# Second attention of a hybrid transformer layer: the band mask moves from the scores in front of the exponential to the probabilities behind it

## The chip, the cores and the metric

The kernel runs on all 8 cores of one Trainium2 chip. Each core works alone on its own samples (one latent sample of 2048 tokens and two context prompts of 256 tokens), with the same program. The metric is the device time in microseconds of the slowest core; lower is better.

## The reference, cut to what matters

One layer: a half-step SwiGLU, two attentions side by side whose outputs are gated, merged and projected, a second half-step SwiGLU, a last norm. The change touches only the second attention on latent tokens, a windowed attention with 8 query heads on 2 key heads, one softmax over a band of 3 blocks of 128 keys, 256 context keys and one sink logit:

```python
def swa_latent(q, k, v, ck, cv, sink):
    ...
    k_band, v_band = band(k), band(v)          # own block, the one before, the one behind
    qi = np.arange(BLOCK)[:, None]
    kj = np.arange(3 * BLOCK)[None, :]
    mask = (np.abs(kj - BLOCK - qi)[None] <= SWA_WINDOW) & (key_pos >= 0) & (key_pos < n)
    band_logits = jnp.einsum('bnqkgd,bnjkd->bkgnqj', qb, k_band).astype(jnp.float32) * scale
    band_logits = jnp.where(mask, band_logits, NEG_INF)
    ctx_logits = jnp.einsum('bnqkgd,blkd->bkgnql', qb, ck).astype(jnp.float32) * scale
    p = softmax_f32(jnp.concatenate([band_logits, ctx_logits, sink_col], axis=-1))
    p_band = p[..., :3 * BLOCK].astype(v.dtype)
    p_ctx = p[..., 3 * BLOCK:3 * BLOCK + l].astype(v.dtype)
    out = (jnp.einsum('bkgnqj,bnjkd->bnqkgd', p_band, v_band)
           + jnp.einsum('bkgnql,blkd->bnqkgd', p_ctx, cv))
```

The scale is 1/8 (head size 64). No maximum is subtracted in the kernel; the exponentials are summed by a product with ones, and the sink is added to that sum.

## The kernel before, in words

`build()` first writes a list, `plan`, of all work in one order. Each engine then walks the same list, picks out what is its own, and issues it in that order; semaphores tie the engines together. So no engine can pass a waiting instruction of its own.

Both attentions run as steps. A step (`Step`) is one group of keys against up to 512 queries for a pair of heads (`c`, 0 to 3), so its scores are 128 keys by 2 x 512 in two PSUM banks. In the second attention (`br` 1) a unit is one tile of 512 queries for one pair of heads: for latent tiles t = 0 to 3 the five steps ctx, band, band, ctx, band, called c0, b0, b1, c1, b2 here, and for the prompts (t = 4) two steps. There are 4 x 5 = 20 units, and 48 band steps, of which 8 have 768 columns instead of 1024. The loop over a queue of steps writes, for index i: the scores of step i (`"S"`); the division of a unit that has ended (`"div"`); a filler where step i-3 is the first of its unit (`"pj"`: the projection of the next query tile, 8 matmuls of 512 columns, 17 in all); the product with the values of step i-3 (`"PV"`, LOOK = 3).

What the engines do for a band step, before:

- TensorE writes the scores to a slot of two PSUM banks. Three slots go round among steps and fillers, so each user waits until the slot's user three places back has been read. `step_read` says what that is: for `na` (first attention) and `band` steps the addition on VectorE (`l_full`), for the other steps the exponential on ScalarE (`p_full`).
- VectorE (L1045) reads the scores from PSUM, scales them by 1/8, adds a table and writes 32-bit numbers to `tmpn` (two buffers, `l_tile`). The table of a band step is `band`, bf16, 0 or -30000.
- ScalarE (L879) takes the exponential of `tmpn` into `sqb`, bf16 (four buffers, `p_tile`). Steps without a table skip VectorE: ScalarE (L882) takes the exponential straight from PSUM with the scale 1/8.
- TensorE (L754) multiplies `sqb` with the values and with ones, into banks 4 and 5, which collect a whole unit. At a unit's end VectorE copies both banks to `osb` (L1054, "evacuation"; the next unit's first product waits for it, `o_ev`), ScalarE takes a logarithm (L893) and an exponential (L895), GpSimd multiplies (L1162).

VectorE and GpSimd also turn each filler's result by the rotary angles: on VectorE a shuffle (L1027) and a product (L1029), both from PSUM; on GpSimd a product (L1185) and a sum (L1189). A tile of the prompts is only copied (L1020). `band` is loaded by a DMA in front of the second attention. Behind it come the merge of the two attentions (L560, L904, L1066), the output projection and the second SwiGLU.

Of the kernel before, what the change touches and what calls it, by code (L numbers as in the profile page):

```python
# [9 lines left out]
ALU = mybir.AluOpType  # L10
# [8 lines left out]
NT = 5  # L19
EPS = 1e-6  # L20
NEG = -30000.0
G = 2
NG = NF // G
LOOK = 3
# [11 lines left out]
SEG_AT = {}  # L36
# [32 lines left out]
class Step:  # L69


    def __init__(self, br, c, kind, t, n, **more):
        self.br, self.c, self.kind, self.t, self.n = br, c, kind, t, n
        self.m = more.get("m", 0)
        self.g, self.row0, self.seg = more.get("g", 0), more.get("row0", 0), more.get("seg")
        self.parts = more.get("parts", ())
        self.first = self.final = False
        self.no = self.bias_no = self.unit = None
        self.slot, self.prev = 0, None


# [24 lines left out]
def build():  # L106
# [37 lines left out]
    plan = []  # L144
# [147 lines left out]
        proj("kn", 0, t)  # L292

    before_att = list(B.freed)
    steps, units, biased, steps_end, ended = [], [], [], {}, []
    slots = {"turn": 0, 0: None, 1: None, 2: None}

    def slot(user):
# [17 lines left out]
    for br in range(2):  # L316
        if br == 1:
            for t in range(NT):
                fillers([("ks", 0, t), ("qs", 0, t)] if t < 3 else [("ks", 0, t)])
            ahead = [("qs", c, t) for c in range(4) for t in range(NT)][3:]  # L320
        queue = [s for c in range(4) for s in steps_of(br, c)]
        for i in range(len(queue) + LOOK):
            if i < len(queue):
                s = queue[i]
                s.no = len(steps)
                steps.append(s)
                if s.kind in ("na", "band"):
                    s.bias_no = len(biased)
                    biased.append(s)
                if s.first:  # L330
                    units.append(s)
                s.unit = len(units) - 1
                s.slot, s.prev = slot(s)
                steps_end[br, s.c] = len(steps)
                plan.append(("S", s))
            if ended:
                plan.append(("div", ended.pop(0)))
            if i >= LOOK:
                s = queue[i - LOOK]
                if s.first:  # L340
                    if br == 0:
                        fillers([("qn", s.c + 1, s.t), ("kn", s.c + 1, s.t)] if s.c < 3 else [("vs", 0, s.t)])
                    elif ahead:
                        fillers([ahead.pop(0)])
                plan.append(("PV", s))
                if s.final:
                    ended.append(s)
        plan.append(("div", ended.pop(0)))
# [23 lines left out]
    with ExitStack() as st:  # L372
        def sem(name):
            return st.enter_context(nc.semaphore(name))
# [3 lines left out]
        d_prm, d_band = sem("d_prm"), sem("d_band")  # L378
# [8 lines left out]
        d_bias = [sem(f"d_bias{i}") for i in range(2)]  # L387
# [7 lines left out]
        d_st = [sem(f"d_st{i}") for i in range(4)]  # L395
        sq_full, sq_free, sq_add = sem("sq_full"), sem("sq_free"), sem("sq_add")
        rs_exp, tm_full, h_done, fin_norm = sem("rs_exp"), sem("tm_full"), sem("h_done"), sem("fin_norm")
        s_full, l_full, p_full, p_free = sem("s_full"), sem("l_full"), sem("p_full"), sem("p_free")
        o_full, o_ev, o_ln, o_rec, y_done = [sem(n) for n in ("o_full", "o_ev", "o_ln", "o_rec", "y_done")]
        r_dve, r_mul, r_done = sem("r_dve"), sem("r_mul"), sem("r_done")  # L400
        m_done, m_sg = sem("m_done"), sem("m_sg")
# [143 lines left out]
        def pe(e):  # L545
            def step_read(s):

                if s.kind in ("na", "band"):
                    e.wait_ge(l_full, s.bias_no + 1)
                else:  # L550
                    e.wait_ge(p_full, s.no + 1)
# [11 lines left out]
            for p in plan:  # L563
# [151 lines left out]
                elif what == "PV":  # L715
# [25 lines left out]
                    else:  # L741
                        off = 0
                        for mb, n0, n1 in s.parts:
                            n = 128 * (n1 - n0 + 1)
                            todo.append((off, n, mb, slice((n0 - 4 * s.t) * 128, (n1 + 1 - 4 * s.t) * 128)))
                            off += n
                    e.wait_ge(p_full, s.no + 1)

                    for i, (off, n, blk, where) in enumerate(todo):
                        for b in (4, 5):  # L750
# [33 lines left out]
        def act(e):  # L784
# [20 lines left out]
            for p in plan:  # L805
# [39 lines left out]
                elif what == "gate":  # L845
                    ph, g, t, j = p[1:]
                    ug = gu[ph, g, t, j, "gate"]
                    i = 2 * fno[ph, g, t] + j
                    e.wait_ge(ps_full[ug.b], ug.full)
                    if i >= 2:  # L850
                        u = gu[(*fsteps[(i - 2) // 2], j, "up")]
                        e.wait_ge(ps_free[u.b], u.done)
                    e.activation(sgb[i % 2][:], banks[ug.b], AF.Silu).then_inc(ps_free[ug.b], 1)  # L853
                elif what == "pj":
                    name, i, t = key = p[1:]
                    u = u_pj[key]
                    if key in stores:
                        store(key)
                    elif name == "vn" and t % 2 == 1:
                        e.wait_ge(ps_full[u.b], u.full)  # L860
                        e.copy(vn[:, t, :], banks[u.b]).then_inc(ps_free[u.b], 1)
                    elif name == "qn" and i == 0:
                        e.wait_ge(ps_full[u.b], u.full)
                        if t == 4:
                            e.copy(qn[0][:, tsl(t)], banks[u.b]).then_inc(ps_free[u.b], 1)
                        else:
                            e.copy(qn[0][:, tsl(t)].rearrange("p (r b c) -> p r b c", r=8, b=4),
                                   banks[u.b].rearrange("p (r c b) -> p r b c", r=8, b=4)).then_inc(ps_free[u.b], 1)
                elif what == "S":
                    s = p[1]  # L870
                    if s.no >= 4:
                        old = steps[s.no - 4]
                        if old.final:
                            e.wait_ge(o_full, old.unit + 1)
                        else:
                            e.wait_ge(p_free, old.no - old.unit + 1)
                    if s.kind in ("na", "band"):
                        e.wait_ge(l_full, s.bias_no + 1)
                        e.activation(p_tile(s), l_tile(s), AF.Exp).then_inc(p_full, 1)  # L879
                    else:  # L880
                        e.wait_ge(s_full, s.no + 1)
                        e.activation(p_tile(s), s_banks(s), AF.Exp, scale=0.125).then_inc(p_full, 1)  # L882
                elif what == "div":
                    s = p[1]
                    n = s.unit
                    if n == 0:
                        e.activation(es[:], sinks, AF.Exp).then_inc(a_es, 1)
                        e.wait_ge(a_es, 1)
                    if n >= 2:
                        e.wait_ge(y_done, n - 1)  # L890
                    e.wait_ge(o_ev, n + 1)
                    add = 0.0 if s.br == 0 else es[:, s.c:s.c + 1]
                    e.activation(rstd[:, n % 2, :], osb[:, n % 2, 1, :], AF.Ln, bias=add, scale=1.0).then_inc(o_ln, 1)  # L893
                    e.wait_ge(o_ln, n + 1)
                    e.activation(rstd[:, n % 2, :], rstd[:, n % 2, :], AF.Exp, scale=-1.0).then_inc(o_rec, 1)  # L895
                elif what == "mg":
                    dc, t = p[1:]
                    n = dc * NT + t
                    bg1, bg2, bb1, bb2 = u_mg[dc, t]
                    if n >= 2:  # L900
                        e.wait_ge(m_done, n - 1)
                    for u, i in ((bg1, 0), (bg2, 2)):
                        e.wait_ge(ps_full[u.b], u.full)
                        e.activation(tmpn[:, i + n % 2, :], banks[u.b], AF.Sigmoid).then_inc(ps_free[u.b], 1)  # L904

        def dve(e):
# [16 lines left out]
            for p in plan:  # L923
# [61 lines left out]
                elif what == "pj":  # L985
# [27 lines left out]
                    else:  # L1013
# [11 lines left out]
                        if n >= 2:  # L1025
# [2 lines left out]
                                         ).then_inc(r_dve, 1)  # L1028
                        e.tensor_tensor(ropet[:, 2 * (n % 2) + 1, :], banks[u.b], csT[:, load % 2, 0, :], ALU.mult  # L1029
                                        ).then_inc(ps_free[u.b], 1)  # L1030
                elif what == "S" and p[1].kind in ("na", "band"):
                    s = p[1]
                    k = s.bias_no
                    if s.kind == "band":
                        if s.c == 0 and s.t == 0:
                            e.wait_ge(d_band, 16)
                        table = band[:, s.m, 0:s.n].unsqueeze(1).to_broadcast([128, 2, s.n])
                    else:
                        if s.seg == "t01":
                            e.wait_ge(d_bias[s.c % 2], 16 * (s.c // 2 + 1))  # L1040
                        table = bias[s.c % 2][:, :, SEG_AT[s.seg]:SEG_AT[s.seg] + s.n]
                    e.wait_ge(s_full, s.no + 1)
                    if k >= 2:
                        e.wait_ge(p_full, biased[k - 2].no + 1)
# [261 lines left out]
def _consts():  # L1306
# [12 lines left out]
        sin[p] = np.sin(ang) * (-1.0 if dd < 16 else 1.0)  # L1319
    tok = ORDER[:128]  # L1320
    kj, qi = tok[:, None], tok[None, :]
    free, low, high = np.zeros((128, 128)), np.where(kj <= qi, 0.0, NEG), np.where(kj >= qi, 0.0, NEG)
    band = np.concatenate([low, free, high, high, low, free, high, low, free, high, low, free], axis=1).astype(np.float32)
    at = (np.arange(4)[:, None] * TILE + ORDER[None, :]).reshape(-1)
    cos, sin = cos[:, at], sin[:, at]
# [120 lines left out]
```

## Time and profile before

| | |
|---|---|
| times of the runs | 1913.76, 1914.98, 1973.66 us; median 1914.98 |
| profiled execution, slowest core (core 5) | span 1911.4 us from first to last instruction |
| spans of the eight cores in it | 1906.9 to 1911.4 us |
| what lies around the span | no time of the profiled execution other than its span is given; the median of the runs is 3.6 us above it |
| busy share over the span | TensorE 94%, VectorE 63%, ScalarE 34%, GpSimd 13% |
| second attention, from its first scores to the first merge product that reads its results | 895.46 to 1035.60 us |

In the rows below PE is TensorE's matmuls, PEld its weight loads, DVE VectorE, ACT ScalarE, POOL GpSimd. `L712` is a line of the kernel; `out<-in` are its names of tensors. A wait is written [us <-what released it].

### The profile page before, as it was taken

The page shows a single profiled execution, that of the slowest core. Times are in us where ns is not written, and L with a number is a line of the kernel's source. Part 1 is how long each engine was busy: PE and PEld are TensorE (multiplying, and loading weights), DVE is VectorE, ACT ScalarE, POOL GpSimd, SP SyncE. Part 2 cuts the span into 40 slices and gives each one's busy share as a digit, 9 for nine tenths or more (in the row PEclk, how much of TensorE's full clock was granted, in tenths as well). Part 3 has the DMA queues.
Part 4 walks back from the last instruction along what each step waited for, and adds up shares of the span by engine and source line. Part 5 has one row for each costly group of instructions (what it writes and reads, how often), then busy time and mean ns, then how long its engine had stood idle before and what let it go on. Part 6 is the DMA issues. An engine that isn't in the chain of part 4 may idle for free.

```text
span 1911.4 us, 30959 instructions; the slowest of 8 cores (1906.9 to 1911.4 us)
## 1 busy us (share of the span) xinstructions
PE 1796.7 (94%) x10123; PEld 816.5 (43%) x10123; DVE 1206.8 (63%) x1710; ACT 643.1 (34%) x943; POOL 244.5 (13%) x249
## 2 busy tenths in 40 slices
PE   2799999999999998998888999999999999999996
PEld 1344444444444344444333444444444444444442
DVE  1387666666667935666775344457776666666688
ACT  2562111111114655674886222245511111111144
POOL 1000000000003200225452000023100000000043
PEclk9899999999999999999999999999999999999998
DMA  9943323333111543532223211071031111111114
GB/s 182 226 100 56 69 42 69 65 56 56 34 34 79 144 100 70 93 82 59 65 67 83 56 34 34 6 193 45 1 67 23 34 20 26 34 34 34 34 45 176
DMA packets 21784, 130.28 MB, mean 68 GB/s; under 512 B 2560, under 2 KB 3968, under 8 KB 12672
## 3 DMA queue, kind: packets, MB, share of 16 engines
q0 software_dynamic: 12672, 74.63, 22.7%
q1 hardware_dynamic: 8960, 53.68, 8.0%
q8 instruction: 89, 1.46, 0.3%
q14 instruction: 63, 0.52, 0.1%
HBM read 178.67 MB, written 23.59 MB: 106 GB/s over the span
## 4 chain that ended last, share of the span: by engine, by line
PE 82%; DVE 4%; issue 4%; DMA 4%; ACT 3%; POOL 1%; another core or an unknown queue 0%; DVEq 0%; ACTq 0%; POOLq 0%; SPq 0%
PE ps L607 38%; PE ps L560 19%; PE ps L623 19%; DMA wslot<-f1w 3%; PE ps L754 2%; PE ps L712 2%; DVE tmpn L1045 2%; ACT sqb L882 2%; DMA nv_na<-vst 1%; DVE xT L983 1%; DVE xT L954 1%; PE ps L593 1%; DVE osb L1054 1%; PE ps L577 1%; POOL ssum L1151 0%
## 5 line engine op out<-in xcount | busy, mean ns | idle before, releaser
L607 PE MATMUL ps<-hT,wslot 128*128 128x512 bf16 x3520 | 837.6, 381 | 12.7 <-DMA wslot<-f1w 7.7
L983 DVE SCALAR_TENSOR_TENSOR xT<-ps,scal,xT 128x512 f32<-128x512 f32 x880 | 619.4, 744 | 184.6 <-PE ps L623 183.5
L607 PEld LDWEIGHTS ps<-hT,wslot 128*128 128x128 bf16 x3520 | 345.5, 98 | 435.6 <-issue 27.5
L623 PE MATMUL ps<-actb,wslot 128*128 128x512 bf16 x1760 | 457.7, 382 | 8.5 <-DVE xT L983 3.3
L853 ACT ACTIVATE sgb<-ps 128x512 f32<-128x512 f32 x220 | 131.2, 596 | 802.7 <-PE ps L607 802.4
L623 PEld LDWEIGHTS ps<-actb,wslot 128*128 128x128 bf16 x1760 | 169.8, 98 | 222.1 <-issue 27.2
L972 DVE TENSOR_TENSOR actb<-ps,sgb 128x512 bf16<-128x512 f32 x220 | 151.9, 691 | 165.4 <-PE ps L607 151.7
L560 PE MATMUL ps<-hT,w_g 128*128 128x512 bf16 x640 | 145.4, 380 | 0.0
L1066 DVE TENSOR_TENSOR tmpn<-ps,tmpn 128x512 f32<-128x512 f32 x80 | 55.3, 692 | 121.5 <-PE ps L560 121.5
L879 ACT ACTIVATE sqb<-tmpn 128x1024 bf16<-128x1024 f32 (+4 forms) x104 | 96.9, 948 | 65.4 <-DVE tmpn L1045 45.8
L843 ACT ACTIVATE hT<-tmpn,scal 128x512 bf16<-128x512 f32 x120 | 83.6, 717 | 79.6 <-DVE tmpn L960 79.4
L826 ACT ACTIVATE sqb<-xT 128x512 bf16<-128x512 f32 x160 | 90.0, 619 | 34.2 <-DMA xT<-x_fm 16.1
L960 DVE SCALAR_TENSOR_TENSOR tmpn<-xT,scal,rstd 128x512 f32<-128x512 f32 x120 | 95.0, 813 | 10.2 <-ACT rstd L837 10.0
L904 ACT ACTIVATE tmpn<-ps 128x512 f32<-128x512 f32 x80 | 47.7, 597 | 155.6 <-PE ps L560 155.6
L560 PEld LDWEIGHTS ps<-hT,w_g 128*128 128x128 bf16 x640 | 62.7, 98 | 76.2 <-issue 1.4
L754 PE MATMUL ps<-sqb,one 128*64 128x512 bf16 (+12 forms) x688 | 82.1, 278 | 0.0
L882 ACT ACTIVATE sqb<-ps 128x1024 bf16<-128x1024 f32 x80 | 79.3, 1010 | 4.2 <-PE ps L712 4.2
L1162 POOL TENSOR_TENSOR yT<-osb,rstd 128x512 bf16<-128x512 f32 x40 | 52.1, 1303 | 218.8 <-ACT rstd L895 218.8
L560 PE MATMUL ps<-hT,w_qk 128*128 128x512 bf16 x320 | 74.0, 385 | 2.6 <-ACT sqb L882 2.0
L560 PE MATMUL ps<-yT,w_g 128*128 128x512 bf16 x320 | 75.6, 379 | 0.3 <-POOL yT L1162 0.3
L1151 POOL TENSOR_TENSOR ssum<-ssum,sqb 128x512 f32<-128x512 f32 x55 | 68.5, 1246 | 25.9 <-ACT sqb L826 19.5
L1096 POOL DMA_DIRECT2D wslot<-f2w x22 | 11.7, 532 | 462.4 <-PE ps L607 326.1
(102 smaller groups left out, 1198.5 us busy)
## 6 DMA issues: line engine op xcount, KB each, us to landing
adas<-w_ada POOLq DMA_DIRECT2D x17, 1024.0 KB, 12.7
wslot<-f1w POOLq DMA_DIRECT2D x11, 1024.0 KB, 9.5
wslot<-f2w POOLq DMA_DIRECT2D x11, 1024.0 KB, 8.6
xT<-x_fm SPq DMA_DIRECT2D x5, 2048.0 KB, 17.4
scrX<-xT SPq DMA_DIRECT2D x5, 2048.0 KB, 7.8
xT<-scrX SPq DMA_DIRECT2D x5, 2048.0 KB, 12.9
csT<-c_cs SPq DMA_DIRECT2D x16, 512.0 KB, 3.9
y_fm<-xT SPq DMA_DIRECT2D x8, 1024.0 KB, 3.9
```

Of the source, the lines that this page charges most:

```text
L560: mm = e.matmul(out, lhs, rhs, start=(i == 0), stop=(i == n - 1))
L607: mm = e.matmul(banks[u.b], wv[:, c, j * 128:(j + 1) * 128], hT[:, c, tsl(t)], start=(c == 0), stop=(c == 7))
L623: mm = e.matmul(banks[u.b], wdv[:, j, dc * 128:(dc + 1) * 128], actb[k % 3][:, j, :], start=(j == 0), stop=(j == G - 1))
L754: mm = e.matmul(out, values(s, hh, blk) if b == 4 else one64[:], p_tile(s)[:, hh, off:off + n], start=s.first and i == 0, stop=s.final and ...
L826: e.activation(sqb[:, c, :], xT[:, HOME[t], c, :], AF.Square).then_inc(sq_full, 1)
L843: e.activation(hT[:, c, tsl(t)], tmpn[:, i % 4, :], AF.Identity, bias=scal[:, ph, 1, c, kind(t):kind(t) + 1], scale=1.0).then_inc(h_done, 1)
L853: e.activation(sgb[i % 2][:], banks[ug.b], AF.Silu).then_inc(ps_free[ug.b], 1)
L879: e.activation(p_tile(s), l_tile(s), AF.Exp).then_inc(p_full, 1)
L882: e.activation(p_tile(s), s_banks(s), AF.Exp, scale=0.125).then_inc(p_full, 1)
L960: e.scalar_tensor_tensor(tmpn[:, i % 4, :], xT[:, HOME[t], c, :], scal[:, ph, 0, c, kind(t):kind(t) + 1], rstd[:, n % 3, :], ALU.mult, ALU ...
L972: e.tensor_tensor(actb[k % 3][:, j, :], banks[bu.b], sgb[i % 2][:], ALU.mult).then_inc(ps_free[bu.b], 1)
L983: e.scalar_tensor_tensor(xT[:, HOME[t], dc, :], banks[u.b], scal[:, ph, 2, dc, kind(t):kind(t) + 1], xT[:, HOME[t], dc, :], ALU.mult, ALU. ...
```

## The change

The table of the band steps becomes 0 where a key is masked and 2^127 where it isn't. The exponential of a band step is taken straight from PSUM by ScalarE, as for the ctx steps. Behind it VectorE takes, in place in `sqb`, the minimum of the bf16 probabilities and the bf16 table. The plan gets an entry `"mask"` for this, written behind the scores of the following step. The product with the values waits for the minimum (`k_full`), the reuse of the slot for the exponential (`p_full`). The first attention keeps its addition.

```diff
@@ the loop that writes the plan
-                if s.kind in ("na", "band"):
+                if s.kind == "na":
                     s.bias_no = len(biased)
                     biased.append(s)
+                if s.kind == "band":
+                    s.band_no = bands.pop()
+                    bands.append(s.band_no + 1)
...
                 plan.append(("S", s))
+                if 0 < i and queue[i - 1].kind == "band":
+                    plan.append(("mask", queue[i - 1]))
@@ pe, step_read
-                if s.kind in ("na", "band"):
+                if s.kind == "na":
                     e.wait_ge(l_full, s.bias_no + 1)
                 else:
                     e.wait_ge(p_full, s.no + 1)
@@ pe, PV
-                    e.wait_ge(p_full, s.no + 1)
+                    if s.kind == "band":
+                        e.wait_ge(k_full, s.band_no + 1)
+                    else:
+                        e.wait_ge(p_full, s.no + 1)
@@ act, S
-                    if s.kind in ("na", "band"):
+                    if s.kind == "na":
                         e.wait_ge(l_full, s.bias_no + 1)
                         e.activation(p_tile(s), l_tile(s), AF.Exp).then_inc(p_full, 1)
                     else:
@@ dve
-                elif what == "S" and p[1].kind in ("na", "band"):
+                elif what == "mask":
+                    s = p[1]
+                    if s.band_no == 0:
+                        e.wait_ge(d_band, 16)
+                    e.wait_ge(p_full, s.no + 1)
+                    e.tensor_tensor(p_tile(s), p_tile(s), band[:, s.m, 0:s.n].unsqueeze(1).to_broadcast([128, 2, s.n]),
+                                    ALU.min).then_inc(k_full, 1)
+                elif what == "S" and p[1].kind == "na":
@@ constants
-    free, low, high = np.zeros((128, 128)), np.where(kj <= qi, 0.0, NEG), np.where(kj >= qi, 0.0, NEG)
+    free, low, high = np.full((128, 128), MOST), np.where(kj <= qi, MOST, 0.0), np.where(kj >= qi, MOST, 0.0)
```

## Rows read from the trace of the kernel before

**Rows 1.** Windows: first and third of three rounds of five units, then the end.
```profile
core 5: us, PE busy (x) PEld busy (x) DVE busy (x) ACT busy (x) POOL busy (x), PEclk, DMA share, GB/s
908.50:941.10 32.60, 28.94 (x246) 11.95 (x246) 24.96 (x31) 27.06 (x33) 14.95 (x12) 1.00 0.24 76
...
973.70:1006.70 33.00, 29.01 (x244) 11.94 (x245) 25.23 (x31) 27.01 (x33) 16.37 (x14) 1.00 0.16 50
1006.70:1035.60 28.90, 22.51 (x177) 9.70 (x178) 15.23 (x14) 23.20 (x28) 8.57 (x9) 0.88 0.16 28
```

**Rows 2.** Waits in 908.5 to 1006.7 us: total us, times, longest.
```profile
ACT sqb L879 <- DVE tmpn L1045: 12.6, 14, 1.5
PE ps L754 <- ACT sqb L879: 5.5, 12, 0.8
PE ps L712 <- ACT sqb L882: 3.4, 12, 0.3
ACT sqb L879 <- PE ps L754: 3.2, 4, 1.4
PE ps L560 <- ACT sqb L882: 2.0, 3, 0.7
```

**Rows 3.** Timeline of ScalarE over one unit: start us, us, instruction.
```profile
913.14 1.06 ACT L879 ACTIVATE sqb<-tmpn 128x1024 bf16<-128x1024 f32 x1 [0.61 <-PE ps L754]
914.10 1.01 ACT L882 ACTIVATE sqb<-ps 128x1024 bf16<-128x1024 f32 x1
915.01 2.08 ACT L879 ACTIVATE sqb<-tmpn 128x1024 bf16<-128x1024 f32 x2
...
917.90 0.71 ACT L893 ACTIVATE rstd<-osb,es 128x512 f32<-128x512 f32 x1
918.70 0.63 ACT L895 ACTIVATE rstd<-rstd 128x512 f32<-128x512 f32 x1
```

**Rows 4.** Timeline of TensorE in the same unit.
```profile
915.25 0.39 PE L712 MATMUL ps<-qs,cks 64*128 64x512 bf16 x2 [0.28 <-ACT sqb L882]
...
915.58 1.90 PE L560 MATMUL ps<-hT,w_qs 128*128 128x512 bf16 x8
...
917.41 0.41 PE L754 MATMUL ps<-sqb,cvs 128*64 128x512 bf16 x2
...
917.96 0.39 PE L712 MATMUL ps<-qs,ks 64*128 64x256 bf16 x4
```

**Rows 5.** Groups of VectorE by form: count, busy us, mean ns, idle before.
```profile
L1054 DVE COPY osb<-ps 128x1024 f32<-128x1024 f32 x40 | 48.6, 1216 | 18.1 <-PE ps L754 18.1
L1045 DVE SCALAR_TENSOR_TENSOR tmpn<-ps,band 128x1024 f32<-128x1024 f32 x40 | 48.1, 1219 | 9.4 <-PE ps L712 7.9 <-ACT sqb L879 1.3
...
L1070 DVE TENSOR_TENSOR mT<-tmpn 128x512 bf16<-128x512 f32 x40 | 27.7, 693 | 4.2
...
L1027 DVE STREAM_SHUFFLE ropet<-ps 128x512 f32<-128x512 f32 x20 | 14.8, 738 | 0.2
```

**Rows 6.** Group of GpSimd by form, its rotary product.
```profile
L1185 POOL TENSOR_TENSOR ropet<-ropet,csT 128x512 f32<-128x512 f32 x20 | 25.4, 1269 | 3.4 <-DVE ropet L1027 3.4
```

**Rows 7.** Timeline of VectorE and GpSimd in another stage, the norm at 1273 us.
```profile
1273.11 0.74 DVE L960 SCALAR_TENSOR_TENSOR tmpn<-xT,scal,rstd 128x512 f32<-128x512 f32 x1
...
1274.59 1.15 POOL L1151 TENSOR_TENSOR ssum<-sqb 128x512 f32<-128x512 bf16 x1 [32.43 <-ACT sqb L826]
1274.81 1.48 DVE L960 SCALAR_TENSOR_TENSOR tmpn<-xT,scal,rstd 128x512 f32<-128x512 f32 x1
```

**Rows 8.** Timeline of ScalarE: a wait at the start, exponentials of c1 at the end.
```profile
906.43 1.06 ACT L879 ACTIVATE sqb<-tmpn 128x1024 bf16<-128x1024 f32 x1 [2.63 <-DVE tmpn L1045]
...
1008.36 1.01 ACT L882 ACTIVATE sqb<-ps 128x1024 bf16<-128x1024 f32 x1
...
1015.16 1.01 ACT L882 ACTIVATE sqb<-ps 128x1024 bf16<-128x1024 f32 x1
...
1022.77 1.00 ACT L882 ACTIVATE sqb<-ps 128x1024 bf16<-128x1024 f32 x1
```

More of the change, by code:

```diff
@@ L21 @@
 NEG = -30000.0
+MOST = 2.0 ** 127
 G = 2
@@ L77, in __init__ @@
         self.first = self.final = False
-        self.no = self.bias_no = self.unit = None
+        self.no = self.bias_no = self.band_no = self.unit = None
         self.slot, self.prev = 0, None
@@ L294, in build @@
     before_att = list(B.freed)
-    steps, units, biased, steps_end, ended = [], [], [], {}, []
+    steps, units, biased, bands, steps_end, ended = [], [], [], [0], {}, []
     slots = {"turn": 0, 0: None, 1: None, 2: None}
@@ L397, in build @@
         rs_exp, tm_full, h_done, fin_norm = sem("rs_exp"), sem("tm_full"), sem("h_done"), sem("fin_norm")
-        s_full, l_full, p_full, p_free = sem("s_full"), sem("l_full"), sem("p_full"), sem("p_free")
+        s_full, l_full, p_full, p_free, k_full = sem("s_full"), sem("l_full"), sem("p_full"), sem("p_free"), sem("k_full")
         o_full, o_ev, o_ln, o_rec, y_done = [sem(n) for n in ("o_full", "o_ev", "o_ln", "o_rec", "y_done")]
@@ L1030, in dve @@
                                         ).then_inc(ps_free[u.b], 1)
-                elif what == "S" and p[1].kind in ("na", "band"):
+                elif what == "mask":
[6 more added lines that the diff above has]
+                elif what == "S" and p[1].kind == "na":
                     s = p[1]
                     k = s.bias_no
[L1034 to L1041, printed above, removed]
+                    if s.seg == "t01":
+                        e.wait_ge(d_bias[s.c % 2], 16 * (s.c // 2 + 1))
+                    table = bias[s.c % 2][:, :, SEG_AT[s.seg]:SEG_AT[s.seg] + s.n]
                     e.wait_ge(s_full, s.no + 1)
```

## The prediction

> **What bounds the kernel now.** I first read the table of the 40 slices for where the stage lies: the second attention is 140 of 1911 us (895 to 1035), and it is one of the few places where TensorE isn't full. Behind it TensorE is nearly always busy to the end, so what this stage gains or loses should arrive at the end whole. Then the windows, by rounds of five units (four latent, one prompt) [rows 1]: the three rounds take 32.6, 32.6 and 33.0 us (first and third shown), with TensorE's rows busy 28.9, ScalarE's 27.0, VectorE's 25.2. No engine is full; three in a ring wait for each other. Which wait ends last is in the table of waits [rows 2]. In three rounds (98.2 us) TensorE waits 5.5 + 3.4 + 2.0 = 10.9 us, always for an exponential. ScalarE waits 12.6 + 3.2 = 15.8 us, always in front of the exponential of a band step (L879); the 3.2 put down to TensorE are the same wait, since the addition ends at about the same moment. So the chain is scores, addition on VectorE, exponential, product with the values, and it runs through VectorE in front of the engine that is short of work. Per round TensorE is without a wait (98.2 - 10.9) / 3 = 29.1 us, ScalarE (98.2 - 15.8) / 3 = 27.5. TensorE's 29.1 is the floor of a round: the most that three rounds can give is 10.9 us.
>
> **The change part by part.** All costs are per unit or round; there are three full rounds, a start and an end.
>
> *ScalarE.* An exponential out of `tmpn` goes on to the next after 0.96 us (913.14 to 914.10), one out of PSUM after 0.91 (914.10 to 915.01) [rows 3]. 48 band steps save some 0.05 us each, 0.15 a unit. The logarithm and exponential of a division take 0.80 + 0.63 = 1.43 [rows 3]. Five exponentials and a division are then 5 x 0.91 + 1.43 = 6.0 us a unit. The wait for the addition goes; late next is either TensorE or the new wait behind the exponential.
>
> *TensorE.* Its work doesn't change. A score step takes 0.33 us (915.25 to 915.58), a filler 1.83 (915.58 to 917.41), a product with the values 0.55 (917.41 to 917.96) [rows 4]: 5 x (0.33 + 0.55) + 1.83 = 6.2 a unit. So a unit can't go below 6.2, and ScalarE's 6.0 lies beside it.
>
> *The slot.* A band step's banks were free after the addition, which could run ahead of ScalarE through the two buffers of `tmpn`; now they are free after ScalarE's own turn. The tightest place is the filler: its slot's user three places back is the unit's b0, so it needs that exponential. ScalarE can come round to it every 6.0 us, TensorE to the filler every 6.2. So I cost it at nothing, covered by these 0.2 us a unit; without the cover it costs what ScalarE is late, once a unit; at the prompts' two steps, where the slot already was freed by ScalarE and the filler waits, 2.0 us in three rounds [rows 2], it stays, 0.6 a round.
>
> *VectorE's minimum.* No row has two bf16 operands on VectorE. From above: L1045 with the same table and as many elements, 1.22 us. From below: L1070, the same kind of instruction with all operands in SBUF and as many bytes per operand (512 of 4 bytes for 1024 of 2), 0.69 [rows 5]. A gain below 0.69 is excluded as far as the sum goes, since TensorE's 6.2 then decides. I take 0.69, since the kind of instruction, its memory and its bytes are L1070's; 1.22 stays as an end. The Trainium skill, "VectorE: DVE Perf Modes", section "The perf-mode tier table", gives tensor_tensor on bf16 in SBUF the double rate, 1224 ns for 2048 elements; half of that would be 0.61, and the sum would be the one for 0.69.
>
> *What meets it.* The addition had one operand in PSUM, the minimum has both in SBUF. In another stage L960, with both large operands in SBUF, takes 0.74 us alone and 1.48 when it starts 0.22 us behind an instruction of GpSimd that lasts 1.15 [rows 7]: it waits for GpSimd's end. GpSimd has a division and two rotary instructions a unit, and is busy 16.4 of 33.0 us in a round [rows 1]; each lasts some 1.27 [rows 6]. A minimum meets one half of the time and then waits half of 1.27 on average: +0.32. So m = 0.69 + 0.32 = 1.0 us.
>
> *The new wait.* VectorE's order in a unit becomes: minimum b1, rotary pair of the filler, minimum b2, minimum b0 of the next unit, evacuation, minimum b1. Each minimum now waits for ScalarE, and the evacuation is queued behind the minimum of the next unit's b0. The next unit's first product waits for the evacuation, and on TensorE the scores of b2 stand behind that product. This closes a ring: minimum m, evacuation 1.22 [rows 5], product 0.55, scores 0.33 [rows 4], exponentials of b2, c0 and b0 0.91 + 0.91 + 1.01 [rows 3], and three hand-overs between engines of 0.14 each (ScalarE's end at 915.11 to TensorE's start at 915.25 [rows 3, 4]): m + 5.35. The rotary pair, a shuffle of 0.74 [rows 5] and a product costed alike, stood in front of the addition of b2 and held the exponential; now it stands beside ScalarE's work, and has over 1 us until the third slot after needs its banks. VectorE's load is 3m + 1.22 + 1.5, with m = 1.0 5.7 us.
>
> *The sum.* A unit takes the larger of 6.2 and m + 5.35: 6.35. A round is four of these plus the prompts' unit: 29.1 - 4 x 6.2 = 4.3, with the 0.6 above 4.9. So 4 x 6.35 + 4.9 = 30.3 against 32.7: 2.4 a round, 7.2 in three. At the start ScalarE stands 2.63 us before its first full band exponentials [rows 8], as three additions queue behind a rotary pair; TensorE's filler behind them can begin some 1 us earlier: 1. At the end, from 1007 on, there are no fillers and ScalarE leads; its units are 6.8 and 7.6 us apart (c1 at 1008.36, 1015.16, 1022.77 [rows 8]), and would be 6.35: 1.7, less 0.6 as the last unit now waits for its last minimum: 1. No DMA is added or moved. `band` has the same size, and its wait moves behind the first exponential; it is loaded long before. Together 9.2 us: the profiled execution's 1911.4 becomes 1902.2. The median stands 3.6 above that execution's span: 1906.
>
> **The rivals.**
> - *TensorE closes up.* All its waits go, in three rounds 10.9 us, with 1 at the start and 2.4 at the end (two units of 6.0 for the 14.4 from 1008.36 to 1022.77): 14.3 us, 1901. For it: ScalarE's 6.0 leaves slack. Against it: the ring needs m below 0.85.
> - *The minimum runs at one element at a time.* m = 1.22: 31.2 a round, 4.5 + 0.5 + 0.5, 1909. With the 0.32 of GpSimd, m = 1.54: 32.4 a round and nothing left at either end: 1914. The wait in front of the exponential has become one behind it. For it: L1045's own rate with the same table, repeated for two heads.
> - *Slower.* Every minimum loses a whole GpSimd instruction: m = 0.69 + 1.27 = 1.96 or 1.22 + 1.27 = 2.49. The ring is then 7.3 or 7.8 us, a round 34.1 or 36.3; three rounds lose 4 or 11, start and end 2 to 4: 1921 to 1930. It decides from m = 1.6 on, where 4 x (m + 5.35) + 4.9 is the 32.7 of before. For it: the two engines run in lockstep, the rotary pair on GpSimd begins when minima are due. Against it: GpSimd is busy half of the time. The Trainium skill, "SBUF — State Buffer", section "SBUF: two separate sides", calls the pair of ports that VectorE and GpSimd share an exclusive lock, held for a whole instruction, also against VectorE with two SBUF inputs; the 1.48 us of L960 agrees.
> - *It does not reach the end.* ScalarE's free time is filled by a wait for scores instead, since the slots are freed later: no gain, 1913 to 1917. For it: ScalarE's and TensorE's shares are only 0.2 us apart. Against it: the addition's waits [rows 2] fall away whatever the slots do.
>
> **How the numbers follow.** Forecast (1903 to 1908) 0.55; TensorE closes up 0.10; slow minimum (1909 to 1914) 0.18; no gain 0.08; slower 0.08; other 0.01. The range reaches 1899 to 1916: it leaves out the slower case and the outer edges. About 2% (38 us) is what a measurement of this kernel tells from no change. Faster by that would need more than all of TensorE's waits in the stage; slower would need 1.9 us more in each of 20 units, a minimum of some 3.5 us. So within 2% holds 0.97.
>
> **What would show it.** L1045 on `band` and L879 on `tmpn` are gone in the stage; 48 minima appear, 0.6 to 0.8 us when GpSimd is idle and up to 2 beside it; ScalarE's wait for VectorE is gone there; rounds of 30 to 30.5 us; TensorE's remaining waits are for the evacuation, the minimum, and exponentials at the prompts. Wrong if minima last over 1.2 us alone, if the rounds stay near 32.7 with ScalarE waiting for scores, or if the merge stage gives the time back.

## The result, and the profile after

The changed kernel takes 1899.37 us (median of 5), the one before, measured beside it, 1914.46: ratio 0.9920, 95% interval 0.9907 to 0.9934, so 15 us less. That is a small change, under 1%, but clear of none. The range (1899 to 1916) held it by 0.4 us; the forecast itself (1903 to 1908, likeliest 1906) was too high, by 6.6 us at its likeliest, and the rival "TensorE closes up" (1901) comes closest. In some executions, of all kernels here, the cores of one die are slower; every ratio below leaves these out.

The profiled execution took 1899.57 us with a span of 1898.0 (core 7). On core 5 the second attention, from the first scores to the first merge product that reads its results, got shorter by 14.0 us, from 140.1 (895.46 to 1035.6) to 126.1 (895.7 to 1021.8), and that core's span fell from 1911.4 to 1897.2. The eight cores differ (12.4 to 18.1 us in the stage, 10.6 to 18.6 in the span), but on their mean the stage lost 14.5 us and the span 14.1. So what the stage gained arrived at the end, and the merge gave hardly any of it back.

The windows of the changed kernel, three rounds of five units and the end, as [rows 1]. Here and below the rows of the changed kernel are from core 7, the slowest of its profile, where those of the kernel before are from core 5:

```profile
909.70:938.70 29.00, 28.50 (x246) 11.74 (x244) 21.12 (x31) 26.38 (x33) 17.20 (x12) 1.00 0.28 82
938.70:967.90 29.20, 28.50 (x246) 11.75 (x245) 21.27 (x31) 26.44 (x33) 18.84 (x14) 1.00 0.24 77
967.90:997.10 29.20, 28.50 (x246) 11.77 (x245) 21.27 (x31) 26.43 (x33) 18.85 (x14) 1.00 0.18 58
997.10:1023.50 26.40, 20.81 (x176) 9.12 (x175) 13.17 (x15) 21.60 (x27) 8.72 (x9) 0.94 0.17 30
```

A round is 29.0 to 29.2 us in place of 32.6 to 33.0, and TensorE's rows fill 28.5 of it. The three rounds give 98.2 - 87.4 = 10.8 us, next to the 10.9 us of waits that TensorE had in [rows 2]. The end gives 2.15 (28.57 us from the last filler to the first merge product that reads the results, now 26.42), the start 1.4 (from the first scores to the second filler 13.4, now 12.0; over all cores 13.3 to 14.2 before, 11.8 to 14.0 now). GpSimd's busy time is the one that grew, from 16.4 to 18.9 a round.

Waits in those rounds (909.7 to 997.1 us), as [rows 2]; TensorE has one kind left, ScalarE none for VectorE in front of a step's exponential (the logarithm of a division, L902, still waits for the evacuation):

```profile
PE ps L763 <- DVE osb L1065: 1.4, 3, 0.5
ACT rstd L902 <- DVE osb L1065: 6.2, 12, 1.0
ACT sqb L891 <- PE ps L718: 0.6, 3, 0.2
DVE sqb L1045 <- ACT sqb L891: 18.8, 22, 1.4
```

The waiting has changed sides: VectorE now waits for ScalarE (18.8 us), where ScalarE waited for VectorE (12.6). VectorE isn't short of time (21 of 29 us a round), so its own waiting costs nothing; what the minima cost is measured below, in the run without them.

Timeline of ScalarE over one unit, as [rows 3], and of TensorE, as [rows 4]:

```profile
912.74 4.66 ACT L891 ACTIVATE sqb<-ps 128x1024 bf16<-128x1024 f32 x5
...
917.59 0.72 ACT L902 ACTIVATE rstd<-osb,es 128x512 f32<-128x512 f32 x1 [0.20 <-DVE osb L1065]
918.41 0.63 ACT L904 ACTIVATE rstd<-rstd 128x512 f32<-128x512 f32 x1
918.94 4.45 ACT L891 ACTIVATE sqb<-ps 128x1024 bf16<-128x1024 f32 x5
```

```profile
915.63 0.39 PE L718 MATMUL ps<-qs,cks 64*128 64x512 bf16 x2
915.96 1.90 PE L566 MATMUL ps<-hT,w_qs 128*128 128x512 bf16 x8
917.84 0.41 PE L763 MATMUL ps<-sqb,cvs 128*64 128x512 bf16 x2
...
922.18 1.90 PE L566 MATMUL ps<-hT,w_qs 128*128 128x512 bf16 x8
```

ScalarE takes five exponentials without a gap, one every 0.91 us ((4.66 - 1.01) / 4; the second five hold a step of 768 columns and are shorter), and the division; a unit is 6.2 us on both engines (912.74 to 918.94; 915.96 to 922.18). TensorE goes from scores to filler without a wait, where it waited 0.28 us before.

VectorE's groups, as the band line in [rows 5], and its timeline beside GpSimd's, as [rows 7]:

```profile
L1045 DVE TENSOR_TENSOR sqb<-sqb,band 128x1024 bf16<-128x1024 bf16 x40 | 33.4, 834 | 26.4 <-ACT sqb L891 26.4
L1045 DVE TENSOR_TENSOR sqb<-sqb,band 128x768 bf16<-128x768 bf16 x8 | 7.2, 895 | 1.1 <-ACT sqb L891 1.1
```

```profile
917.41 0.68 DVE L1045 TENSOR_TENSOR sqb<-sqb,band 128x1024 bf16<-128x1024 bf16 x1
...
920.05 1.01 DVE L1045 TENSOR_TENSOR sqb<-sqb,band 128x1024 bf16<-128x1024 bf16 x1 [0.62 <-ACT sqb L891]
```

```profile
919.24 1.27 POOL L1173 TENSOR_TENSOR yT<-osb,rstd 128x512 bf16<-128x512 f32 x1 [4.94 <-ACT rstd L904]
920.47 1.72 POOL L1196 TENSOR_TENSOR ropet<-ropet,csT 128x512 f32<-128x512 f32 x1
```

A minimum alone is 0.68 us, all 48 are 0.85 on average. The one at 920.05 falls into a division on GpSimd, which ends at 920.51, and takes 1.01; the rotary product that GpSimd starts meanwhile takes 1.72 in place of 1.27. So both engines pay.

At the end, without fillers, TensorE waits for the evacuation once a unit:

```profile
1005.34 0.41 PE L763 MATMUL ps<-sqb,cvs 128*64 128x512 bf16 x2 [1.66 <-DVE osb L1065]
...
1011.55 0.41 PE L763 MATMUL ps<-sqb,cvs 128*64 128x512 bf16 x2 [1.80 <-DVE osb L1065]
...
1017.22 0.30 PE L763 MATMUL ps<-sqb,vs 128*64 128x256 bf16 x2 [1.58 <-DVE osb L1065]
```

These units are 6.2 us apart (1005.34 to 1011.55); before, [rows 8], 6.8 and 7.6.

The 7.6 isn't all ScalarE's pace, and the 2.15 us at the end aren't all the addition's. TensorE has two clock levels, 2.4 and 1.2 GHz, shown as a granted clock of 1.00 and 0.50. On core 5 before, TensorE waits 1.68 us in front of a product with the values at 1015.49; by the end of that wait it has fallen to 0.50, and it stays there for some 3 us (columns as [rows 1]):

```profile
1016.00:1018.00 2.00, 2.00 (x16) 0.68 (x12) 0.72 (x1) 1.41 (x3) 0.30 (x1) 0.50 0.00 0
```

Core 7 before keeps 1.00 in these units, and there the exponentials of c1 start at 1008.47, 1015.28 and 1021.60, 6.8 and 6.3 us apart. Before, six of the eight cores have two such falls of the clock between the last filler and the merge, and their ends take 28.4 to 28.7 us; two cores have one, and theirs take 27.1 and 27.2. After the change every core has one, and the ends take 26.3 to 26.7. So some 1.3 of the 2.15 us is a fall that no longer comes, and 0.8 is the units. Three cores before also have such falls in their rounds, which then take 34.0 to 34.6 us; after the change no core has one there. Why the falls became fewer isn't shown.

### The profile page after: what moved, and what is told of

Read it like the earlier page. It is cut to its first block, busy times and chain, and to the rows that moved or that the text cites. A ratio compares the mean times of both kernels' runs of the same rounds, so it can differ in the third digit from the quotient of the medians.

```text
span 1898.0 us, 30909 instructions; the slowest of 8 cores (1890.7 to 1898.0 us)
## 1 busy us (share of the span) xinstructions
PE 1792.7 (94%) x10123; PEld 814.6 (43%) x10123; DVE 1191.0 (63%) x1710; ACT 640.6 (34%) x943; POOL 252.1 (13%) x249
## 4 chain that ended last, share of the span: by engine, by line
PE 85%; DVE 4%; DMA 3%; issue 3%; ACT 3%; POOL 1%; another core or an unknown queue 0%; DVEq 0%; ACTq 0%; POOLq 0%; SPq 0%
PE ps L613 39%; PE ps L566 20%; PE ps L629 19%; PE ps L763 3%; PE ps L718 2%; DMA ada<-w_ada 2%; ACT sqb L891 1%; DVE tmpn L1056 1%; DMA nv_na<-vst 1%; DMA wslot<-f1w 1%; DVE xT L992 1%; DVE xT L963 1%; DVE osb L1065 1%; PE ps L599 1%; PE ps L583 1%
## 5 line engine op out<-in xcount | busy, mean ns | idle before, releaser
L613 PE MATMUL ps<-hT,wslot 128*128 128x512 bf16 x3520 | 838.1, 381 | 12.4 <-ACT hT L852 8.5
L613 PEld LDWEIGHTS ps<-hT,wslot 128*128 128x128 bf16 x3520 | 345.3, 98 | 435.6 <-issue 25.2
L891 ACT ACTIVATE sqb<-ps 128x1024 bf16<-128x1024 f32 (+1 forms) x128 | 120.4, 1007 | 9.7 <-PE ps L718 9.7
L566 PE MATMUL ps<-mT,wo 128*128 128x512 bf16 x320 | 69.7, 379 | 0.0
```

Of the source, the lines that this page charges most:

```text
L566: mm = e.matmul(out, lhs, rhs, start=(i == 0), stop=(i == n - 1))
L613: mm = e.matmul(banks[u.b], wv[:, c, j * 128:(j + 1) * 128], hT[:, c, tsl(t)], start=(c == 0), stop=(c == 7))
```

## The experiments

Each ratio is to the kernel before on the same chip; the changed kernel's is 0.9920. "Round" is from the first filler of a pair of heads to that of the next, five units later.

**The price of the minimum.** Twice over (`table` stands for the slice of `band`):

```diff
-                    e.tensor_tensor(p_tile(s), p_tile(s), table, ALU.min).then_inc(k_full, 1)
+                    e.tensor_tensor(p_tile(s), p_tile(s), table, ALU.min).then_inc(k_half, 1)
+                    e.wait_ge(k_half, s.band_no + 1)
+                    e.tensor_tensor(p_tile(s), p_tile(s), table, ALU.min).then_inc(k_full, 1)
```

> Every minimum is taken twice, the second behind a wait for the first (the result is the same). Ring theory (the prediction's: minimum, evacuation, next unit's first product, scores and exponential of b2, c0, b0 close a ring of m + 5.35 us): a minimum of now 0.85 us on average becomes some 1.7, the ring 7.0 against TensorE's 6.2, rounds of 32 to 33 us in place of 29.1, so 1909 to 1914 us. Rival (the minimum has slack, the ring is shorter than was summed): rounds stay under 30, 1899 to 1903 us.

Ratio 1.0085 (1.007 to 1.010), 1930 us: 31 us above the changed kernel. Rounds are 38.1 us. The two minima in 950.6 to 1026.9 us, and the waits of TensorE there:

```profile
L1047 DVE TENSOR_TENSOR sqb<-sqb,band 128x1024 bf16<-128x1024 bf16 x21 | 21.9, 1045 | 1.8 <-ACT sqb L892 1.8
L1049 DVE TENSOR_TENSOR sqb<-sqb,band 128x1024 bf16<-128x1024 bf16 x20 | 19.1, 955 | 2.1
```

```profile
PE ps L764 <- DVE sqb L1049: 10.0, 8, 1.6
PE ps L764 <- DVE osb L1068: 7.7, 6, 2.0
```

The direction is the theory's, the size is not: 16 us more than its upper end. Minima also got slower singly (1.05 and 0.96 us), presumably as they meet GpSimd more often, so that m is 2.1 with the hand-over between the two, and m + 5.35 would be 7.45; latent units took 7.9 to 8.8, and 9.9 behind the prompts. The granted clock also falls to 0.50 in these rounds, for some 3 us each; what that costs here isn't known. By VectorE's own load, 3m + 2.6, they should take 8.9, or 8.2 where the rotary pair is only a copy. VectorE's groups add up to some 73 of the 76.3 us. So at that price VectorE is simply full. This run shows that the minimum becomes the bound somewhere between 0.85 and 2.1 us; it doesn't show that the ring does it.

Without any minimum, the product waiting for `p_full`:

> Leaves out the mask: keys outside the band count, no minimum is issued, the product with the values waits for the exponential. Theory (TensorE is the bound of the rounds now): rounds stay at 28.5 to 29.1 us, only the run of units without fillers at the end and the last unit gain, 1896 to 1899 us. Rival (the minimum still holds the rounds): 1 us a unit comes back, under 1892 us.

Ratio 0.9892 (0.9878 to 0.9907), 1893.3 us, 3 us below the theory's range and above the rival's. No wait of TensorE is left in the rounds, which are 28.2 us:

```profile
908.82 1.90 PE L566 MATMUL ps<-hT,w_qs 128*128 128x512 bf16 x8
...
937.01 1.90 PE L566 MATMUL ps<-hT,w_qs 128*128 128x512 bf16 x8
...
965.21 1.90 PE L566 MATMUL ps<-hT,w_qs 128*128 128x512 bf16 x8
```

So the minima still cost 6 us: 0.8 to 1.0 a round, of which 0.58 lies in the unit behind the prompts (6.10 us from filler to filler, 6.68 with minima), and 2.4 at the end (24.1 against 26.4). In that 2.4 the clock has a part again: without minima it stays at 1.00 through the end on all eight cores, with them it falls once on each. The run with half of b2's minimum, below, lets one see how much: its two cores without a fall have ends of 25.2 and 25.4 us, its six others 26.4 to 26.7. So a fall is some 1.2 us of the 2.4. These 28.2 us are also TensorE's own floor of a round, 0.9 under the 29.1 that the prediction took.

**Which addition cost the time before.** Two mixed kernels: the changed one, with the addition kept for some band steps (each with its own table, the others with the minimum). The diff is the first one's, which adds b2's; the second has `(0, 1)` in place of `(2,)`:

```diff
+                s.pre = s.kind == "na" or s.kind == "band" and s.m in (2,)
...
-                if s.kind == "na":
+                if s.pre:
                     e.wait_ge(l_full, s.bias_no + 1)
```

> The changed kernel, but the last band step of every unit (b2) keeps the addition in front of its exponential; b0 and b1 have the minimum. Theory (what was lost before stood in front of the exponential of b2, whose addition came behind the filler and its rotary pair): most of the loss returns, 1909 to 1914 us. Rival (every addition cost the same share, as VectorE's load): a third of 15 us returns, 1904 us.

> The counterpart: b0 and b1 keep the addition, b2 has the minimum. Theory: little returns, 1899 to 1903 us, as the additions of b0 and b1 run ahead of ScalarE. Rival: two thirds of 15 us return, 1909 us.

Ratios 1.0043 (1.0029 to 1.0056), 1922 us, and 1.0017 (1.0008 to 1.0026), 1917 us. Both are slower than either whole kernel, by little (0.4% and 0.2% against the one before), which neither theory nor rival had. Rounds are 35.1 and 33.8 us. With b2 added, in one unit (TensorE, VectorE, ScalarE):

```profile
954.52 1.89 PE L567 MATMUL ps<-hT,w_qs 128*128 128x512 bf16 x8 [0.63 <-ACT sqb L892]
962.42 1.89 PE L567 MATMUL ps<-hT,w_qs 128*128 128x512 bf16 x8 [0.63 <-ACT sqb L892]
```

```profile
956.75 0.73 DVE L1037 STREAM_SHUFFLE ropet<-ps 128x512 f32<-128x512 f32 x1
957.38 0.68 DVE L1039 TENSOR_TENSOR ropet<-ps,csT 128x512 f32<-128x512 f32 x1
957.97 1.22 DVE L1062 SCALAR_TENSOR_TENSOR tmpn<-ps,band 128x1024 f32<-128x1024 f32 x1
```

```profile
959.28 1.06 ACT L889 ACTIVATE sqb<-tmpn 128x1024 bf16<-128x1024 f32 x1 [1.54 <-DVE tmpn L1062]
960.25 1.92 ACT L892 ACTIVATE sqb<-ps 128x1024 bf16<-128x1024 f32 x2
```

Here is a closed ring, read off row by row: filler 954.52, rotary pair to 958, addition of b2 to 959.2, exponentials of b2, c0 and b0 to 962.2, next filler 962.42. It takes 7.9 us. It exists since the filler now waits for the exponential of b0, as its banks are freed there, while that exponential stands on ScalarE behind the one of b2, which waits for an addition behind the filler.

With b0 and b1 added, the other order hurts:

```profile
947.73 1.00 DVE L1046 TENSOR_TENSOR sqb<-sqb,band 128x1024 bf16<-128x1024 bf16 x1 [2.60 <-ACT sqb L892]
948.65 2.34 DVE L1062 SCALAR_TENSOR_TENSOR tmpn<-ps,band 128x1024 f32<-128x1024 f32 x2
```

```profile
949.95 2.19 ACT L889 ACTIVATE sqb<-tmpn 128x1024 bf16<-128x1024 f32 x2 [1.42 <-DVE tmpn L1062]
```

The addition of b0 stands on VectorE behind the minimum of b2, which waits for ScalarE (2.60 us); then ScalarE waits for that addition (1.42). An addition needs VectorE ahead of ScalarE, a minimum needs it behind; in this order of the queue it can't be both. Other orders of the mixed kernels were not tried. So these two runs don't answer which addition cost the time. The next two do without minima: the kernel before, some band steps left unmasked.

> The kernel before, without any mask on b2, the last band step of a unit (its keys outside the band count); b0 and b1 keep their additions, no minimum anywhere. Theory (before, the wait stood in front of b2's exponential, behind filler, rotary pair and addition): rounds fall from 32.7 to 29 to 30 us, 1900 to 1905 us. Rival (every addition cost the same share): a third of the gain, 1909 us.

> The kernel before, without any mask on b0 and b1; b2 keeps its addition, no minimum anywhere. Theory (the banks of b0 are now freed by the exponential, so the next filler waits for it: filler 1.83, rotary pair 1.35, addition of b2 1.22, exponentials of b2, c0, b0 2.83, hand-overs: a ring of 7.5 us a unit, as with the addition on b2 and minima on b0 and b1): rounds of 35 us, 1917 to 1923 us although two additions of three and all minima are gone. Rival (the minima made that run slow): 1900 to 1909 us.

Without b2's addition: 0.9938 (0.9919 to 0.9956), 1903.7 us, rounds of 30.4 us: the theory holds (its 29 to 30 us a round were a little low), and taking away one addition of three, the one behind filler and rotary pair, gives 11 us where the whole change gives 15. (Like the run without minima, these two kernels leave masks out, so they are no versions to keep.) Without the additions of b0 and b1: 0.9997 (0.9967 to 1.0026), about 1916 us, rounds of 34.5 us on core 5, which the rows below are from (36.2 in the one where the granted clock falls). Two additions of three and all minima are gone, and it isn't faster. So what b0's and b1's additions cost by themselves can't be read from this run: the ring below holds it. The time is just under the forecast (1917); the end without fillers got 3.5 us shorter there (25.1 us, 1015.16 to 1040.28), without the two falls of the clock that core 5 had before. It has the ring of the mixed kernel:

```profile
917.38 1.89 PE L561 MATMUL ps<-hT,w_qs 128*128 128x512 bf16 x8 [0.63 <-ACT sqb L883]
925.21 1.89 PE L561 MATMUL ps<-hT,w_qs 128*128 128x512 bf16 x8 [0.63 <-ACT sqb L883]
```

**The slot by itself.** The kernel before with one line changed:

```diff
             def step_read(s):
-                if s.kind in ("na", "band"):
+                if s.kind == "na":
                     e.wait_ge(l_full, s.bias_no + 1)
```

> The kernel before, with one wait changed: TensorE takes a band step's banks again only when the exponential behind the addition is done, not the addition. Theory (the early slot is what kept the ring of filler, rotary pair, addition and three exponentials open before): 7.5 us a unit, 1917 to 1923 us. Rival (slots have slack, as the prediction costed them): within 2 us of before, 1912 to 1916 us.

Ratio 1.0042 (1.0026 to 1.0059), 1923 us, rounds of 34.7 us. The same wait and, on ScalarE, the same idle time in front of b2:

```profile
947.63 1.89 PE L560 MATMUL ps<-hT,w_qs 128*128 128x512 bf16 x8 [0.66 <-ACT sqb L879]
955.06 1.89 PE L560 MATMUL ps<-hT,w_qs 128*128 128x512 bf16 x8 [0.66 <-ACT sqb L879]
```

```profile
959.82 1.06 ACT L879 ACTIVATE sqb<-tmpn 128x1024 bf16<-128x1024 f32 x1 [1.53 <-DVE tmpn L1045]
```

So the theory holds: the later release of the banks, which is part of the change, costs 9 us if it is made alone. (On five of the eight cores a fall of the clock in a round is some 1.5 us of it.) In the changed kernel it costs nothing: no wait of TensorE for an exponential is left in its rounds.

**A better order.** The first try put every minimum behind the product with the values in the plan, and with that behind the rotary pair; b2's was cut to its masked half:

```diff
-                if 0 < i and queue[i - 1].kind == "band":
-                    plan.append(("mask", queue[i - 1]))
...
                 plan.append(("PV", s))
                 if s.final:
                     ended.append(s)
+            if 0 < i <= len(queue) and queue[i - 1].kind == "band":
+                plan.append(("mask", queue[i - 1]))
...
+                    lo, hi = (128, 384) if s.m == 2 else (0, s.n)
```

> The changed kernel with the entry of the minimum put behind the product with the values in the plan (so the evacuation of a unit goes ahead of the minimum of the next unit's b0), and the minimum of b2 only on its two masked blocks of four (256 of 512 columns a head). Theory (the minima still cost at the evacuation, 1.4 us in three rounds, and in the units without fillers at the end): 1895 to 1898 us. Rival (TensorE alone bounds): 1899 us, as the changed kernel.

Ratio 0.9972 (0.9949 to 0.9996), 1911 us, 12 us slower than the changed kernel. The edit did more than its expectation said: b1's minimum went behind the filler's rotary pair, and the product of b1 waits for it. Rounds are 32.3 us where the granted clock stays at 1.00, and up to 34.8 where it falls.

```profile
952.73 2.59 DVE L1046 TENSOR_TENSOR sqb<-sqb,band 128x1024 bf16<-128x1024 bf16 x2
```

```profile
954.05 0.35 PE L763 MATMUL ps<-sqb,vs 128*64 128x384 bf16 x2 [1.13 <-DVE sqb L1046]
```

Then the two edits one by one, the order changed only where a unit ends, and together:

```diff
+                mask = [("mask", queue[i - 1])] if 0 < i and queue[i - 1].kind == "band" else []
+                if i < LOOK or not queue[i - LOOK].final:
+                    plan += mask
...
                 if s.final:
                     ended.append(s)
+                    if i < len(queue):
+                        plan += mask
```

> The changed kernel, with the minimum of the next unit's b0 put behind the evacuation where a unit ends; the other minima keep their place in front of the rotary pair. Theory (evacuation behind minimum costs TensorE 1.4 us of waits in three rounds, and some 0.7 us in each of the last three units, which have no filler to cover it): 1896 to 1898 us. Rival (the evacuation's place is covered, or the minimum of b0 becomes late instead): 1899 us or more.

> The changed kernel, with the minimum of b2 on its two masked blocks of four only. Theory (b2's minimum is covered in the rounds and open only in the last units): 1898 to 1899 us, hardly to be told from the changed kernel. Rival (the time on VectorE counts whole): 16 minima shorter by 0.3 us, 1894 us.

> Both edits together, the best version known. Theory: 1895 to 1897 us; the floor is the 1893 us without any minimum.

| | ratio (interval) | us | round | end |
|---|---|---|---|---|
| changed kernel | 0.9920 (0.9907 to 0.9934) | 1899.4 | 29.0 to 29.2 | 26.4 |
| evacuation ahead of b0's minimum | 0.9932 (0.9918 to 0.9946) | 1901.1 | 29.9 | 25.2 |
| half of b2's minimum | 0.9918 (0.9904 to 0.9931) | 1897.8 | 28.8 to 28.9 | 26.7 |
| both | 0.9922 (0.9908 to 0.9935) | 1898.9 | 29.6 | 24.4 |

Ends are those of the slowest core of each profile; all but the last hold one fall of the clock. None can be told from the changed kernel: half of b2's minimum comes out within 0.2 us of its theory, the two others miss theirs. The theory of the evacuation holds at the end: on cores without a fall "both" takes 24.1 to 24.4 us, half of b2's minimum alone 25.2 and 25.4. It fails in the rounds, where 0.7 us each is lost, as its rival had it. The loss is in the unit behind the prompts, 8.0 us against 6.7: the minimum of b0, now behind 1.22 us of copying, comes late itself, and the rotary pair behind it makes scores late.

```profile
PE ps L766 <- DVE sqb L1048: 3.2, 7, 0.6
PE ps L721 <- DVE ropet L1041: 1.8, 3, 0.6
```

**Less of GpSimd.** Last, the changed kernel without GpSimd's rotary product:

```diff
                     e.wait_ge(r_dve, n + 1)
-                    e.tensor_tensor(ropet[:, 2 * (n % 2), :], ropet[:, 2 * (n % 2), :], csT[:, cs_load(n) % 2, 1, :], ALU.mult
-                                    ).then_inc(r_mul, 1)
                     e.wait_ge(ps_free[u.b], u.done)
-                    e.wait_ge(r_mul, n + 1)
```

> The changed kernel without the rotary product on GpSimd (the sine part isn't multiplied), so GpSimd does two instructions a unit instead of three. Theory (minima and GpSimd hold each other up, 0.68 us alone against 0.85 on average, but TensorE covers it): minima of 0.75 us on average, rounds as they are, 1897 to 1899 us. Rival (this contention is what keeps the changed kernel 6 us above the one without minima): 1893 to 1895 us.

Ratio 0.9903 (0.9888 to 0.9918), 1896.1 us, between theory and rival; the interval overlaps the changed kernel's. The minima hardly changed, which misses the theory's 0.75, since the long ones still meet an instruction of GpSimd, such as the division:

```profile
L1045 DVE TENSOR_TENSOR sqb<-sqb,band 128x1024 bf16<-128x1024 bf16 x40 | 33.6, 841 | 26.2 <-ACT sqb L891 26.2
```

```profile
914.53 1.27 POOL L1173 TENSOR_TENSOR yT<-osb,rstd 128x512 bf16<-128x512 f32 x1 [5.20 <-ACT rstd L904]
...
915.36 0.98 DVE L1045 TENSOR_TENSOR sqb<-sqb,band 128x1024 bf16<-128x1024 bf16 x1 [0.52 <-ACT sqb L891]
```

Nor did the rounds (28.9, 29.2, 29.2), so the 3 us don't come from there. They come from the opening: on core 2 the stretch from the last projections to the second filler is 16.8 us (888.36 to 905.13) against 20.3 (886.59 to 906.90) in the changed kernel, where the first scores wait for rotary work that goes through GpSimd. As the minima kept their length, this run doesn't test the contention; what it costs was not isolated.

## Why the prediction came out as it did

*Right.* The chain was right: what TensorE waited for, exponentials that waited for an addition, is gone from the rounds, which gave 10.8 us. The minimum alone, 0.69 forecast, is 0.68: the row with the same bytes per operand was the near one. The Trainium skill ("VectorE: DVE Perf Modes", section "The perf-mode tier table") gives tensor_tensor on bf16 in SBUF the double rate; half of its 1224 ns for 2048 elements, an estimate of 0.61 us, is 0.07 short of the 0.68 here. That a minimum waits for GpSimd's instruction is in the rows (0.68 became 1.01). The exclusive lock that the Trainium skill describes ("SBUF — State Buffer", section "SBUF: two separate sides") agrees in kind with these rows. GpSimd pays too (1.27 became 1.72), which the prediction didn't count; TensorE has no wait for GpSimd in the rounds. The start (1 forecast, 1.4 measured) and the arrival of the gain at the end were right.

*Right by luck in part: the floor.* That 10.8 us came of 10.9 looks like TensorE at its floor. It isn't: the prediction's 29.1 us a round took off the listed waits alone, and the run without minima does a round in 28.2. So some 13.6 us were to be had in three rounds, and the changed kernel stands 0.8 to 1.0 us a round above the floor. ScalarE's unit, 6.0 us forecast, is 6.2: its exponentials no longer wait for VectorE, but the logarithm of a division waits for the evacuation (6.2 us in three rounds), a wait that the prediction left out.

*Mis-sized: the unit.* The forecast took the larger of 6.2 and m + 5.35 with m = 1.0, 6.35; measured are 6.2 and m = 0.85. The 0.32 us for GpSimd was the error in m: it supposed that minima meet GpSimd half of the time at random; the mean over all 48 gives 0.17. With 0.85 the same formula gives 6.2, TensorE's own. That agreement is no proof of the ring, as the doubled minimum is explained by VectorE's load. In the rounds TensorE waits for the evacuation only behind the prompts; at the end, where it waits once a unit, moving the evacuation ahead of a minimum gains 1 us, as a ring through both would have it.

*Mis-sized: the prompts' unit.* The 0.6 us a round for the filler that waits for ScalarE was kept; that wait is gone, and 0.46 for the evacuation stands there. Of the 1.2 us by which a round came out shorter (30.3 forecast, 29.1 measured), the units are 4 x 0.15 = 0.6, this wait 0.14, and the rest is the floor that was too high.

*Mis-sized: the end and the last step.* The end gave 2.15 in place of 1. The prediction read 6.8 and 7.6 us as ScalarE's pace, but the 7.6 held a stretch at the lower clock, which the 0.88 in [rows 1] hints at; a fall avoided is 1.3 of the 2.15. And the step from the profiled span to the median, taken as 3.6 us, is 1.4 here (1899.4 against 1898.0): 2.2 of the 6.6 us that the likeliest value was off.

*Right by luck in part: the slot.* It was costed at nothing, covered by 0.2 us a unit. That holds in the whole change only. Made alone it costs 9 us, because filler, rotary pair, addition and three exponentials then close a ring of 7.4 to 7.9 us. The change takes the addition out of that ring in the same stroke; the prediction saw the early slot as a small convenience, when it was what kept the kernel before at 7.2 us a unit.

*The rivals.* "TensorE closes up" had the time, and its condition, m below 0.85, was met at its edge; TensorE closed up nearly, not wholly. The slow minimum (1.22) was not seen. "Slower" was one factor of 2.5 in the minimum away: with m = 2.1 the kernel is 0.85% slower than before. "It does not reach the end" was not seen.

## What to carry to other kernels

When a step is moved from one side of an engine to the other in a chain of in-order queues, be wary of moving it for some users of a queue only: the two half-moved kernels here were slower than both whole ones. Look for the one instance of a repeated step that stands behind something long in its queue; here taking away one addition of three gave 11 us, the whole change 15. Before a wait is priced from a stretch where TensorE idles, look at the granted clock there, on every core. And before an early release of a buffer is given up, write down the ring that it keeps open.

## What the runs showed of the hardware

A minimum on VectorE of two bf16 operands in SBUF, one of them read twice through a broadcast over heads, takes 0.68 us for 1024 elements, against 1.22 for the addition from PSUM. Five exponentials of 1024 columns from PSUM in a row go on every 0.91 us, though each is shown as 1.01. VectorE and GpSimd with all large operands in SBUF hold each other up both ways: 0.68 became 1.01, 1.27 became 1.72 in the same microsecond. A fall of TensorE's granted clock to 0.50, some 3 us long, made the end of one and the same kernel some 1.2 us longer on the cores that had it than on those that had not (26.4 to 26.7 against 25.2 and 25.4, with half of b2's minimum).
